# Products of gathered v rows on TensorE: four gathers issued together, one column group for each

## What was changed

`unit` now takes the gathers in groups of four: it waits until all four have landed and their weights are ready, then issues the first half of the columns for all four gathers, one column group after the other, and then the second half for all four. The slots are freed by the matmuls of the second half. `v_rows` rounds both of its bounds down to a multiple of four, so that a group is issued at the call in whose range its last gather lies. The order of the other work on TensorE is as it was, and so are the rings and the order of the gathers.

```diff
                 if k0 == 0:
                     pe.wait_ge(acc_added, n)
-                for k in range(k0, k1):
-                    pe.wait_ge(v_landed[k % SLOTS], 16 * (2 * n + k // SLOTS + 1))
-                    pe.wait_ge(weight_ready, n * TOPK + k + 1)
-                    g = k % GROUPS
+                for first in range(k0, k1, GROUPS):
+                    ks = range(first, first + GROUPS)
+                    for k in ks:
+                        pe.wait_ge(v_landed[k % SLOTS], 16 * (2 * n + k // SLOTS + 1))
+                    pe.wait_ge(weight_ready, n * TOPK + first + GROUPS)
                     for c in range(HALVES):
-                        ins = pe.matmul(acc[c][g * GROUP_ROWS:(g + 1) * GROUP_ROWS, :], weight[:, octet_of(k), :],
-                                        v_ring[:, k % SLOTS, c * BANK:(c + 1) * BANK], start=(k < GROUPS),
-                                        stop=(k >= TOPK - GROUPS), skip_group_check=True)
-                    ins.then_inc(v_slots_free, 1)
+                        for k in ks:
+                            g = k % GROUPS
+                            ins = pe.matmul(acc[c][g * GROUP_ROWS:(g + 1) * GROUP_ROWS, :], weight[:, octet_of(k), :],
+                                            v_ring[:, k % SLOTS, c * BANK:(c + 1) * BANK], start=(k < GROUPS),
+                                            stop=(k >= TOPK - GROUPS), skip_group_check=True)
+                            if c + 1 == HALVES:
+                                ins.then_inc(v_slots_free, 1)
...
                 def v_rows(k0, k1):
+
                     if m >= 0:
-                        unit(m, k0, k1)
+                        unit(m, GROUPS * (k0 // GROUPS), GROUPS * (k1 // GROUPS))
```

## What the kernel has to compute

```python
def peer(x, w_query, sub_keys, expert_u, expert_v):
    ...
    cand_s, cand_i = lax.top_k(cand.reshape(T, PEER_HEADS, PEER_TOPK * PEER_TOPK), PEER_TOPK)
    ...
    expert = i1 * PEER_KEYS + i2
    gate = jax.nn.softmax(cand_s, axis=-1)

    def chunk(args):
        xc, ec, gc = args
        h = jnp.einsum('cd,chkd->chk', xc, expert_u[ec])
        coef = (gc * jax.nn.gelu(h.astype(jnp.float32))).astype(xc.dtype)
        return jnp.einsum('chk,chkd->cd', coef, expert_v[ec])
```

## Baseline

| | |
|---|---|
| time, median of 3 (lowest, highest) | 3132.21 us (3128.74, 3135.16) |
| profiled execution: its time, its span | 3135.87 us, 3134.1 us |
| mean granted TensorE clock | 0.944 |
| PE, DVE, POOL, ACT busy | 79%, 74%, 63%, 20% |
| data moved | 1178.71 MB, mean 376 GB/s |
| gathers of u and v, share of the 16 DMA engines' span | 87.7% |
| chain of waits: PE, DMA, DVE, POOL, issue | 32%, 28%, 23%, 8%, 8% |
| v-row products, all 4096 records (L1017) | 1550.3 us busy, mean 637 ns |
| idle time of GpSimd before v gathers | 649.1 us, of it 392.4 released by TensorE's v-row products |

### Its profile

The page is one execution under the profiler, slowest core; times in us unless marked ns, Lnnn a source line. Parts: engine busy times, 40 slices in busy tenths (PEclk is TensorE's granted clock), DMA queues, the critical chain, the costliest instruction groups (busy, mean ns, idle before and its releaser), DMA issues.

```text
span 3134.1 us, 30988 instructions
## 1 busy us (share of the span) xinstructions
PE 2469.6 (79%) x9176; PEld 1054.1 (34%) x9176; DVE 2330.9 (74%) x5659; ACT 634.5 (20%) x2160; POOL 1968.9 (63%) x2114
## 2 busy tenths in 40 slices
PE   8948888879777878778777878887877777777777
PEld 6634433535322433333322333343332122222211
DVE  2377877878777788778877778868887677777774
ACT  2322222312202222122210221222231011110111
POOL 1046666565666667566667657666767667667675
PEclk9979999999999989989999989898989999999999
DMA  5479999999999999999999999999999999999998
GB/s 163 120 276 399 395 398 398 395 382 394 389 406 406 376 367 394 392 386 374 382 406 406 406 349 380 378 406 343 400 380 406 407 406 406 406 406 406 408 405 338
DMA packets 411094, 1178.71 MB, mean 376 GB/s; under 512 B 36656, under 2 KB 139056, under 8 KB 410928
## 3 DMA queue, kind: packets, MB, share of 16 engines
q0 software_dynamic: 294912, 1073.87, 87.7%
q1 hardware_dynamic: 116016, 102.85, 10.5%
HBM read 1172.38 MB, written 4.19 MB: 375 GB/s over the span
## 4 chain that ended last, share of the span: by engine, by line
PE 32%; DMA 28%; DVE 23%; POOL 8%; issue 8%; ACT 1%; DVEq 0%; SPq 0%; ACTq 0%; POOLq 0%
DMA u_ring<-in_peer_u,expert 16%; PE acc L1017 13%; DMA v_ring<-in_peer_v,row_expert 11%; DVE u_ring L1402 8%; PE qk_bank L807 6%; POOL v_ring L481 4%; POOL u_ring L481 4%; PE vo_bank L814 2%; PE z_bank L860 1%; DVE x_cur L1398 1%; PE vo_bank L948 1%; DVE h L1410 1%; PE vo_bank L887 1%; DVE h L1255 1%; DVE top L1316 1%
## 5 line engine op out<-in xcount | busy, mean ns | idle before, releaser
L1017 PE MATMUL acc<-v_ring,weight 128*32 128x512 f32 x4096 | 1550.3, 637 | 407.6 <-DMA v_ring<-in_peer_v,row_expert 349.9
L1402 DVE CUSTOM_DVE_ANT_0 u_ring<-u_ring,x_cur 128x1024 f32<-128x1024 f32 x1024 | 1225.2, 1217 | 424.1 <-DMA u_ring<-in_peer_u,expert 409.2
L481 POOL DMA_INDIRECT v_ring<-in_peer_v,row_expert x1024 | 976.7, 954 | 649.1 <-PE acc L1017 392.4
L481 POOL DMA_INDIRECT u_ring<-in_peer_u,expert x1024 | 974.8, 952 | 363.5 <-issue 269.7
L1017 PEld LDWEIGHTS acc<-v_ring,weight 128*32 128x32 f32 x4096 | 336.5, 113 | 1409.5 <-DMA v_ring<-in_peer_v,row_expert 751.7
L807 PE MATMUL qk_bank<-peer_xT,w_pq 128*128 128x256 f32 x992 | 227.7, 383 | 0.0
L674 ACT ACTIVATE weight<-row_mask,row_coef 128x32 f32<-128x32 f32 x1024 | 224.0, 307 | 2.1
L657 ACT ACTIVATE gelu_exp<-g 128x16 f32<-128x16 f32 x64 | 13.5, 211 | 943.1 <-DVE g L1419 943.1
L807 PEld LDWEIGHTS qk_bank<-peer_xT,w_pq 128*128 128x128 f32 x992 | 184.8, 191 | 44.8 <-issue 21.8
L1410 DVE TENSOR_TENSOR h<-acc,h 128x512 f32<-128x512 f32 x128 | 82.0, 682 | 37.9 <-PE acc L1017 37.9
L477 POOL TENSOR_SCALAR_AFFINE_SELECT work<-work 128x128 f32<-128x128 f32 x32 | 13.6, 440 | 139.4 <-ACT work L563 139.1
(11 more groups left out here) (216 smaller groups left out, 2466.2 us busy)
## 6 DMA issues: line engine op xcount, KB each, us to landing
w_pq<-in_peer_w_query SPq DMA_DIRECT2D x32, 1024.0 KB
u_ring<-in_peer_u,expert POOLq DMA_INDIRECT x1024, 13.4
v_ring<-in_peer_v,row_expert POOLq DMA_INDIRECT x1024, 13.3
w_queries<-in_sb_w_qkv SPq DMA_DIRECT2D x16, 512.0 KB, 8.6
w_k<-in_sb_w_qkv SPq DMA_DIRECT2D x16, 512.0 KB, 9.9
w_v<-in_sb_w_qkv SPq DMA_DIRECT2D x16, 512.0 KB, 8.6
wo<-in_sb_w_o SPq DMA_DIRECT2D x16, 512.0 KB, 4.8
w_queries<-in_sw_w_qkv SPq DMA_DIRECT2D x4, 2048.0 KB, 39.3
```

The lines of the kernel that those rows point to most:

```text
L481: pool.indirect_dma_start(ring[:, slot, :], None, table.rearrange("l e d -> (l e) d"), bass.IndirectOffsetOnAxis(ap=rows, axis=0), element ...
L1017: ins = pe.matmul(acc[c][g * GROUP_ROWS:(g + 1) * GROUP_ROWS, :], weight[:, octet_of(k), :], v_ring[:, k % SLOTS, c * BANK:(c + 1) * BANK] ...
L1402: dve.tensor_tensor_reduce(row, row, x_cur[:], 1.0, 0.0, ALU.mult, ALU.add, hid[:, n % 2, k:k + 1]).then_inc(u_slots_free, 1)
```

## Measured

The kernel now needs 0.6% more time.

The kernel became slower: 3151.32 us (median of 4, 3146.78 to 3153.43) against 3130.70 us (median of 4, 3128.74 to 3135.16) for the kernel before beside it, a ratio of 1.006 with a 95% interval of 1.0048 to 1.0073. That is 20.6 us, where the prediction had 33.

A forecast was written before the change was run, and what follows sets the result against it. The prediction took gathers to bound the kernel. 24 attention units cost about 48 us, less about 15 us, +33 us: 3165 us, between 3100 and 3230, with chances of 0.23 for faster, 0.17 for the same, 0.60 for slower.

The forecast's parts named there:

- The bound: Where the change acts, gathers bound the kernel; TensorE's v-row time counts only where it holds back a slot and GpSimd's next gather.
- there the groups cost nothing: Plain units of the last stage: the 4.62 us waits grow, but some ten queued gathers should keep the queue from running dry.
- The shallower queue: Everywhere in the kernel: waiting for the fourth gather makes the queue of gathers shallower; no size given.
- Backlog gains nothing: TensorE's v rows: four landed gathers took 1.95 us together, so a backlog overlaps already and gains nothing.
- Later release at the projections: A unit's first v slots come free behind the projections; at 556.88 GpSimd's idle time becomes about 9.6 us instead of 8.30.
- 24 attention units at 1.3 to 2.5 us, less 15 us: Attention units: about 48 us lost, less about 15 us because attention work no longer stands behind single v rows: +33 us.
- Its 1.3 us: Lower cost per attention unit, from the projections at 556.88: GpSimd idle about 9.6 us instead of 8.30.
- its 2.5 us: Upper cost per attention unit, at 1830.07: GpSimd's 6.42 us become about 10, less 1.2 us it waited again afterwards.
- the way to a faster kernel: Window-attention units: transposes and scores reach VectorE earlier, waits shrink 3 us or so in each of 16; then 3095 us.

## Review

### Why the prediction was right in direction and range, and where its sum went wrong

**The main cause.** The change moves v products behind attention work in TensorE's program, and with them the freeing of the ring slots that GpSimd needs for its next gathers; GpSimd issues u and v gathers in turn, so the u gathers behind come later too, and VectorE waits for them. Moving the products alone, each gather still waited for, multiplied and freed by itself, took the kernel from 3130.6 to 3140.8 us, with the stage of stick-breaking attention 27.6 us longer and the two stages of window attention 19.4 us shorter (6.1 and 13.3). In that kernel GpSimd's idle time ahead of v gathers in the first stage grew by 30.3 us (171.6 to 201.9), beside a loss of 27.6. Freeing the slots in fours with the products moved took it to 3146.4 us, and the whole change to 3151.3. So about half of the 20.6 us is the net cost of the moved products; the rest is at the end of the kernel: the stretch behind the last unit's start took 68.3 us before, 68.0 with the products moved, 71.9 with the slots also freed in fours, and 77.2 with the whole change.

**The bound: right.** The prediction said that gathers bound the kernel and that TensorE's time counts only through slots. TensorE's v-row time fell from 1550.3 to 795.6 us and the kernel became 20.6 us slower. In the last stage, without attention, 15 units took 646.7 us before and 646.8 us after: there the groups cost nothing, as forecast. The shallower queue that it named is there too: from issue to landing a v gather took 13.3 us before and 8.9 us after. It put this down to the wait for the fourth gather; with products moved and slots freed in fours, but no such wait, it was already 10.6 us (13.6 with products moved alone), so the freeing in fours is the larger part. The loss in the stages does not hang on it, since that of the moved products came with 13.6 us.

**Backlog gains nothing: right.** The prediction read from one TensorE line (four gathers in 1.95 us) that landed gathers overlap without the change. With the order of matmuls put back inside the groups the kernel took 3151.8 us, and a group 1.95 us at the full clock as against 1.92 us. The Trainium skill, "TensorEngine Tiling (Array Packing)", section "Key Properties", says that tiles operate independently, and the trace agrees: the four column groups overlap in both orders.

**Later release at the projections: right as a cause, wrong as worked out.** It forecast that GpSimd's idle time of 8.30 us at one set of projections would become about 9.6 us. In the trace after, the answering one is 4.61 us. GpSimd had already been held up in the preceding attention unit, for 8.04 us, by a group of products behind a transpose that had itself waited 4.03 us for VectorE. It issued gather 7 of the next attention unit's products 11.0 us after VectorE's copy at the start of the unit, where it had been 6.4 us, and so stood idle there for a shorter time. A sum over single idle times does not hold when the engine that idles is itself delayed; the length of the stage shows the cost. With the products of gathers 0 to 7 alone moved behind projections, scores and queries the first stage lost 17.0 us; with those of gathers 8 to 15 alone moved, behind one more transpose with its attention product and behind the output projections, it lost 12.3 us. The prediction had only the first of these places.

**24 attention units at 1.3 to 2.5 us, less 15 us: wrongly shared out.** The cost lies in the eight units with stick-breaking attention and the units around them (+22.4 us in that stage, 2.8 us for each of the eight). The 16 units with window attention gave back 16.4 us net, where the prediction had them cost more than they won. Its 1.3 us was worked out in a stick-breaking unit, which cost 2.8, and its 2.5 us in a window unit, which won 1.0. What these won is what it gave as the way to a faster kernel: scores no longer stand behind single v rows, and VectorE's wait for them fell from 72.2 to 17.5 us, 3.4 us for each unit where it had said 3. Its waits for u gathers grew from 132.4 to 182.8 us beside that. So the term of the stick-breaking units was too low, that of the window units far too high, and the end was left out; that the sum of +33 us came within 13 us of the measured 20.6 is in part luck, as these errors offset each other.

**The end: missed, +8.9 us.** Behind the last u gather only v gathers are left, and the eight slots are all that is in flight. Freed four at a time, they leave the DMA engines with little work between groups: GpSimd waited up to 5.37 us for a slot where it had waited up to 2.63, and the DMA share fell to 0.34 in one window of 4 us. Freeing in fours with moved products added 3.9 us there, and the common wait for four gathers, at a granted clock of 0.59 in that stretch, the other 5.3 us. How these 5.3 us divide between the wait and the clock was not measured. An estimate from the trace: the group that frees the last four slots and the group that ends the kernel took 3.61 and 3.64 us where 1.92 us is the time at the full clock, so the clock may have up to 3.4 of them.

**What moderates the loss.** Freeing slots in fours with the products left in their old places was far worse than the change: 3193.1 us, 62.5 us above the kernel before. Moved products win time for attention; that kernel had none of that, and its VectorE still waited 63.9 us for window scores. That this is the whole difference between the two kernels is not shown: its first stage, too, was 784.2 us long, against 774.3 us with the products moved as well.

**The granted clock: not the cause in the stages.** It fell from 0.944 to 0.731, as TensorE now sat idle between groups, with a median of 6.6 us ahead of a group in the last stage, and a group of four took 3.64 us at the lower level (1.2 GHz) against 1.92 us at the upper (2.4 GHz). With moved products and slots freed in fours, but each gather multiplied as it landed, the clock was 0.922 and the four stages took 2885.6 us; the whole change took 2883.8 us. The single stages differ by up to 4.4 us, in both directions, so effects that cancel are not excluded. The Trainium skill, "TensorE: Matmul & The Clock Gate", Part 1, names 1.2 GHz when idle and 2.4 GHz when busy as the two states; the trace agrees, with group times in about that ratio.

### What to carry to other kernels

When an engine both uses a ring slot and does other work, the place of the freeing instruction in its program sets how far the loads can run ahead; batching the uses moves that place, even when each use becomes cheaper. Look at each stage apart: here the same moved products cost 27.6 us in one kind of attention and won 19.4 us in two stages of another, and the median hides both. The drain at the end deserves a look of its own: here the ring was released in halves with nothing else in flight to hide the gaps, and it grew from 68.3 to 77.2 us.

### What the runs showed of the hardware that was not expected

The granted clock dropped to about 0.6 although the same products were still issued: in the last stage it was 0.96 with a gather multiplied every 2.6 us and 0.64 with four multiplied together every 10 us. That stage took 646.7 and 646.8 us, so it cost no time there: TensorE's v-row time was off the path. The issue order across column groups changed neither the length of a group (1.92 against 1.95 us) nor the kernel's time (3151.3 against 3151.8 us).
